# One kernel, one change: the up projection of a hybrid decoder step by Strassen's algorithm from its fourth slab on

## What was changed

From the fourth slab on (19 of 22) a slab is treated as a 2 x 2 block problem: inner dimension in two halves, tokens in two halves of 528, and the two branches as the two output blocks. Seven products replace eight, each over 4 inner tiles and in two pieces of 264 token columns: 7 x 2 x 4 x 3 = 168 matmuls in a slab. Four token combinations are made once and split into float16 parts. For each slab VectorE forms the weight combinations, ScalarE writes seven high parts and GpSimd seven low parts. The results of the products are combined by ScalarE and VectorE. The buffers for this take the place of stored h tiles, so 11 of the 22 tiles go to DRAM and are read back at the start of the down projection. At the start of the kernel the lookup tables come first and in two transfers instead of eight, the token columns come in eight pieces instead of four, the first slab's high part is written straight from its float32 form, and its low part is made by VectorE in two halves instead of by GpSimd in one piece.

```diff
...
+UP_PLAIN = 3
+TH2, TC = TOK // 2, TOK // 4
+HKEEP, HSPILL = 8, 11
...
+UP_PRODUCTS = (("a", "x11"), ("d", "t3"), ("c", "t1"), ("b", "t2"), ("a", "x21"), ("d", "t4"), ("c", "x22"))
+UP_GROUPS = ((0, 2), (2, 4), (4, 6), (6, 7))
+UP_BANKS = (("b", "dve"), ("a", "act"), ("d", "dve"), ("c", "dve"))
...
+def up_weight(c, k):
+    if c in (0, 1, 4, 5):
+        return 512 * (c - c % 4) + 2 * P * k + (P if c % 4 == 0 else 0)
+    return 512 * c + P * k
...
         if f < UP_EARLY:
             b.add(("col", SL_UP + f, 0, 2), "act")
             cols(SL_UP + f, (1,), by=("act", "dve"))
+        elif f < UP_PLAIN:
+            cols(SL_UP + f, by=("act", "dve"))
         else:
-            cols(SL_UP + f, by=("act", "dve"))
+            for name, by in UP_BANKS:
+                for n in range(2):
+                    b.add((name + "up", f, n), by)
+            b.last_of_slab[SL_UP + f] = len(b.by) - 1
...
-        HB = [MX0 + TOK * f if f < 8 else G0 + TOK * (f - 8) for f in range(FT)]
+        UP0 = G0 + TOK * HSPILL
+        HB = [G0 + TOK * h_slot(f) for f in range(FT)]
...
+                f = w - SL_UP - 5
+                if 0 <= f - HKEEP < HSPILL:
+                    sp.wait_ge(hl_ready, f + 1)
+                    sp.dma_start(hd[f - HKEEP], arena[:, HB[f]:HB[f] + TOK]).then_inc(h_out, 16)
                 load_slab(w)
-            sp.wait_ge(cn_ready, FT)
...
+            def reload(q, f0, fn, at):
+                sp.dma_start(words(at, fn, TOK), hd[f0:f0 + fn].rearrange("f p n -> p f n")).then_inc(h_in[q], 16)
             sp.wait_ge(filled, plan.last_of_slab[SL_DN - 1] + 1)
+            sp.wait_ge(h_out, 16 * HSPILL)
+            reload(0, 0, 5, MX0)
+            load_slab(SL_DN + 3)
+            reload(1, 5, 3, MX0 + 5 * TOK)
+            sp.wait_ge(hl_ready, FT)
+            reload(2, 8, HSPILL - 8, UP0)
             sp.wait_ge(x1_out, 16 * (TQ + 1))
-            sp.wait_ge(hl_ready, FT)
...
-            for f in range(FT):
+            for f in range(UP_PLAIN):
...
                     cols(SL_UP + f)
...
+            def up_products(f):
+                i = f - UP_PLAIN
+                wh, wl = UWH[f % 2], UWL[f % 2]
+                for c, (name, rhs) in enumerate(UP_PRODUCTS):
+                    xh, xl, k0, t0 = moving[rhs]
+                    if c in (0, 2, 4):
+                        pe.wait_ge(uw_lo, 3 * i + c // 2 + 1)
+                    if c == 6:
+                        pe.wait_ge(slab_lo, SL_UP + f + 1)
+                    if i == 0 and c == 1:
+                        pe.wait_ge(t3_lo, 1)
+                    if i == 0 and c in (2, 3, 5):
+                        pe.wait_ge(t_lo, (1, 2, None, 3)[c - 2])
+                    for n in range(2):
+                        if c < 4:
+                            b = open_bank(pe, (name + "up", f, n))
+                        else:
+                            b = bank((name + "up", f, n))
+                            pe.wait_ge(part_read, 6 * i + 2 * (c - 4) + n + 1)
+                        s = slice(t0 + TC * n, t0 + TC * n + TC)
+                        for k in range(4):
+                            w = slice(up_weight(c, k), up_weight(c, k) + P)
+                            mm(b[:, 0:TC], wh[:, w], xh[:, k0 + k, s], c < 4 and k == 0, False)
+                            mm(b[:, 0:TC], wh[:, w], xl[:, k0 + k, s], False, False)
+                            last = mm(b[:, 0:TC], wl[:, w], xh[:, k0 + k, s], False, k == 3)
+                        last.then_inc(part_filled if c < 3 else filled, 1)
+            for f in range(UP_PLAIN, FT):
+                up_products(f)
...
+            def token_hi(q):
+                act.wait_ge(t3f_ready if q == 2 else tf_ready, 1 if q == 2 else (1, 2, None, 3)[q])
+                act.activation(TH[q], TF[(0, 1, 2, 0)[q]], ACT.Copy).then_inc(t3_hi if q == 2 else t_hi, 1)
...
+            def up_scale(f):
+                w = SL_UP + f
+                act.wait_ge(slab_in[w % NSTAGE], 16 * (w // NSTAGE + 1))
+                act.activation(STG[w % NSTAGE], STG[w % NSTAGE], ACT.Copy, scale=WSC).then_inc(slab_scaled, 1)
+            def up_hi(f):
+                act.wait_ge(sums_ready, f - UP_PLAIN + 1)
+                for g, (c0, c1) in enumerate(UP_GROUPS):
+                    if f < UP_PLAIN + 2:
+                        act.wait_ge(filled, plan.last_of_slab[SL_UP + 2 * (f - UP_PLAIN)] + 1)
+                    elif g == 0:
+                        act.wait_ge(part_filled, 6 * (f - UP_PLAIN - 2) + 4)
+                    else:
+                        act.wait_ge(filled, plan.number(("bdc"[g - 1] + "up", f - 2, 1)) + 1)
+                    ins = act.activation(UWH[f % 2][:, 512 * c0:512 * c1], up_source(f, g), ACT.Copy)
+                    ins.then_inc(uw_hi if g < 3 else slab_hi, 1)
...
+            for f in range(UP_PLAIN, FT):
+                i = f - UP_PLAIN
+                if i:
+                    act.wait_ge(q_ready, 2 * i)
+                for k, (name, dst) in enumerate((("a", UQ1), ("d", UQ7), ("c", UQ5))):
+                    if i and k == 1:
+                        act.wait_ge(c22_ready, i)
+                    for n in range(2):
+                        act.wait_ge(part_filled, 6 * i + 2 * k + n + 1)
+                        act.activation(dst[:, TC * n:TC * n + TC], bank((name + "up", f, n))[:, 0:TC], ACT.Copy,
+                                       scale=UN).then_inc(part_read, 1)
+                if f + 2 < FT:
+                    up_scale(f + 2)
+                if i:
+                    up_silu(f - 1)
+                act.wait_ge(hl_ready, f - 1)
+                for n in range(2):
+                    b = wait_job(act, ("aup", f, n))
+                    act.activation(HF[:, f % 2, TC * n:TC * n + TC], b[:, 0:TC], ACT.Copy, scale=UN).then_inc(freed["act"], 1)
+                if i:
+                    up_hh(f - 1)
+                if f + 2 < FT:
+                    up_hi(f + 2)
+                elif f + 2 == FT:
+                    split(SL_DN)
+            split(SL_DN + 1)
+            up_silu(FT - 1)
+            up_hh(FT - 1)
+            for w in range(SL_DN + 2, SL_DN + NRING):
+                split(w)
             for w in range(SL_DN + NRING, NSLAB):
                 split(w)
...
+            def token_sum(q, terms):
+                ins = dve.scalar_tensor_tensor(TF[q], terms[0][0], 1.0, terms[0][1], ALU.mult, ALU.subtract)
+                for x, op in terms[1:]:
+                    link(ins)
+                    ins = dve.scalar_tensor_tensor(TF[q], TF[q], 1.0, x, ALU.mult, op)
+                ins.then_inc(tf_ready, 1)
...
+            def up_sums(f):
+                w, st = SL_UP + f, STG[(SL_UP + f) % NSTAGE].rearrange("p (k n) -> p k n", n=SLAB)
+                a21, a22, a11, a12 = (st[:, 4 * q:4 * q + 4, c:c + P] for c in (0, P) for q in range(2))
+                s1, s2, s4 = (US[:, 512 * q:512 * q + 512].rearrange("p (k n) -> p k n", n=P) for q in range(3))
+                dve.wait_ge(slab_scaled, w + 1)
+                if f > UP_PLAIN:
+                    dve.wait_ge(slab_lo, w)
+                link(dve.scalar_tensor_tensor(s1, a21, 1.0, a22, ALU.mult, ALU.add))
+                link(dve.scalar_tensor_tensor(s2, s1, 1.0, a11, ALU.mult, ALU.subtract))
+                dve.scalar_tensor_tensor(s4, a12, 1.0, s2, ALU.mult, ALU.subtract)
+                link(dve.scalar_tensor_tensor(a21, a11, 1.0, a21, ALU.mult, ALU.subtract))
+                dve.sem_inc(sums_ready, 1)
...
+            quarter = lambda a, k, t: a[:, 4 * k:4 * k + 4, TH2 * t:TH2 * t + TH2]
+            token_sum(0, ((quarter(XH, 0, 1), quarter(XH, 0, 0)), (quarter(XL, 0, 1), ALU.add), (quarter(XL, 0, 0), ALU.subtract)))
+            dve.wait_ge(tf_ready, 1)
+            token_sum(1, ((quarter(XH, 1, 1), TF[0]), (quarter(XL, 1, 1), ALU.add)))
+            for f in range(UP_PLAIN):
                 w, u = SL_UP + f, UPB[:, f % 2, :]
                 if f >= 2:
...
                     ins.then_inc(freed["dve"], 1)
-                dve.wait_ge(hh_ready, f + 1)
-                if f == 8:
-                    dve.wait_ge(x1_out, 16 * (TQ + 1))
-                dve.scalar_tensor_tensor(HL[f], HF[:, f % 2, :], XS, HH[f], ALU.mult, ALU.subtract).then_inc(hl_ready, 1)
+                up_hl(f)
+                if f == 0:
+                    token_lo(0, 0, 1)
+                    up_sums(UP_PLAIN)
+                if f == 1:
+                    token_lo(1, 1, 2)
...
+            def up_h(f):
+                dve.wait_ge(silu_ready, f + 1)
+                emptied(dve, ("cup", f, 1))
+                emptied(dve, ("aup", f, 1))
+                h = HF[:, f % 2, :]
+                dve.scalar_tensor_tensor(h[:, 0:T], SIL[:, 0:T], 1.0, h[:, 0:T], ALU.mult, ALU.mult)
+                hs = h[:, T:TOK].rearrange("p (b t) -> p b t", t=NT)
+                dve.scalar_tensor_tensor(hs, sampled_up_shifted(SIL), 1.0, hs, ALU.mult, ALU.mult).then_inc(h_ready, 1)
+            for f in range(UP_PLAIN, FT):
```

(166 more changed lines are left out.)

92 lines of the change are left out of this document (61 added, 31 removed).

## The program it belongs to

```python
D_MODEL = 1024; SEQ = 1024; DEC_BATCH = 8; DEC_SEQ = 4; D_FF = 11 * D_MODEL // 4
...
proj = x @ w_in
...
x = layer_norm(DEEPNORM_ALPHA * x + mix, ln1_g, ln1_b)
up = x @ ffn_w_up
u_conv, u_lin = up[..., :D_FF], up[..., D_FF:]
padded = jnp.concatenate([conv_prev.astype(up.dtype), u_conv], axis=1)
conv = sum(padded[:, j:j + T] * ffn_conv_w[j] for j in range(CONV_W)) + ffn_conv_b
h = jax.nn.silu(conv) * u_lin
x = layer_norm(DEEPNORM_ALPHA * x + h @ ffn_w_down, ln2_g, ln2_b)
```

## Where the time went without the edit

| | before |
|---|---|
| median time, 3 runs | 1707.56 us (1707.27 to 1714.22) |
| profiled execution: its time, its span | 1713.04 us, 1711.3 us |
| TensorE (PE) busy | 1600.2 us, 94% |
| VectorE (DVE) busy | 929.2 us, 54% |
| ScalarE (ACT) busy | 665.8 us, 39% |
| GpSimd (POOL) busy | 337.5 us, 20% |
| mean granted TensorE clock | 0.955 |

### Profiler output for the unedited kernel

How to read it: one execution, slowest core, us unless ns; L and a number is a source line. 1 busy time by engine, 2 the same in 40 slices (tenths; PEclk the granted TensorE clock), 3 DMA queues, 4 the chain that set the end, 5 groups by cost and what they waited for, 6 DMA issues and landing times.

```text
span 1711.3 us, 39992 instructions
## 1 busy us (share of the span) xinstructions
PE 1600.2 (94%) x17211; PEld 1160.9 (68%) x17211; DVE 929.2 (54%) x2152; ACT 665.8 (39%) x1145; POOL 337.5 (20%) x209
## 2 busy tenths in 40 slices
PE   6899999979899788988879999999999999999998
PEld 4486666645667566766658866666666666888887
DVE  3699999985767557777532954333333333000046
ACT  4733222114677545666463143333333333211110
POOL 3322111012210211121113022222222222111100
PEclk9999999988999788899889999999999999999999
DMA  8123121333511203010122212111111110511001
GB/s 298 47 75 125 51 92 52 101 134 118 180 53 29 60 18 111 23 41 3 53 112 79 112 65 75 50 50 50 50 50 50 50 50 30 200 50 51 26 26 77
DMA packets 50370, 126.85 MB, mean 74 GB/s; under 512 B 17426, under 2 KB 24338, under 8 KB 42354
## 3 DMA queue, kind: packets, MB, share of 16 engines
q1 hardware_dynamic: 49106, 123.23, 21.2%
q0 software_dynamic: 1088, 1.05, 0.2%
HBM read 100.49 MB, written 23.77 MB: 73 GB/s over the span
## 4 chain that ended last, share of the span: by engine, by line
PE 70%; DVE 21%; ACT 4%; issue 3%; SPq 2%; DMA 1%; DVEq 0%; ACTq 0%
PE bank L2294 66%; DVE arena L2698 12%; PE bank L2457 2%; DVE arena L2718 1%; PE bank L1031 1%; PE bank L976 1%; DVE arena L2734 1%; DVE arena L2658 1%; SPq L924 1%; DVE arena L2716 1%; DVE arena L2719 1%; ACT L1405 1%; DVE arena L1648 0%; DVE arena L2712 0%; PE bank L1911 0%
## 5 line engine op out<-in xcount | busy, mean ns | idle before, releaser
L2294 PE MATMUL bank<-arena 64*64 64x64 f32 (+11 forms) x16504 | 1515.9, 288 | 91.7 <-ACT arena L1378 17.7
L2294 PEld LDWEIGHTS bank<-arena 128*128 128x128 f16 (+7 forms) x16504 | 1083.5, 123 | 523.1 <-issue 133.3
L2810 POOL TENSOR_TENSOR arena<-arena 128x2048 f16<-128x2048 f32 x53 | 216.0, 4078 | 775.0 <-ACT arena L2500 762.5
L2698 DVE TENSOR_SCALAR_CACHE_REDUCE arena<-arena 128x384 bf16<-128x384 f32 (+6 forms) x231 | 196.9, 917 | 1.2
L2499 ACT ACTIVATE arena<-arena 128x2048 f16<-128x2048 f32 x53 | 100.7, 1901 | 167.2 <-PE bank L2294 144.0
L2098 DVE TENSOR_SCALAR arena<-arena 128x1072 f32<-128x1072 f32 x22 | 26.5, 1205 | 172.7 <-issue 165.6
L2516 ACT ACTIVATE arena<-bank 128x352 f32<-128x352 f32 x72 | 33.2, 463 | 189.0 <-PE bank L2294 189.0
L1782 POOL TENSOR_TENSOR arena<-arena 128x512 f32<-128x512 f32 x40 | 54.7, 1377 | 258.4 <-PE bank L2294 127.7
L2500 ACT ACTIVATE arena<-arena 128x2048 f32<-128x2048 f32 x53 | 100.5, 1896 | 0.0
L2110 DVE SCALAR_TENSOR_TENSOR arena<-bank,arena 128x352 f32<-128x352 f32 (+1 forms) x66 | 33.5, 513 | 111.3 <-PE bank L2294 84.5
L2837 POOL TENSOR_TENSOR arena<-arena 128x512 f32<-128x512 f32 (+1 forms) x32 | 38.5, 1206 | 199.6 <-DVE arena L2767 116.0
(11 more groups left out here) (265 smaller groups left out, 1137.7 us busy)
## 6 DMA issues: line engine op xcount, KB each, us to landing
arena<-slabs SPq DMA_DIRECT2D x53, 1024.0 KB, 5.0
arena<-kcache SPq DMA_DIRECT2D x32, 256.0 KB, 2.9
arena<-vcache SPq DMA_DIRECT2D x32, 256.0 KB, 3.1
prw<-arena SPq DMA_DIRECT2D x42, 176.0 KB, 1.9
arena<-xt SPq DMA_DIRECT2D x4, 1056.0 KB, 8.4
x1d<-arena SPq DMA_DIRECT2D x8, 512.0 KB, 2.6
arena<-x1d SPq DMA_DIRECT2D x1, 4096.0 KB, 13.1
y<-arena SPq DMA_DIRECT2D x8, 512.0 KB, 2.6
```

What stands on the lines that cost most here:

```text
L2294: return nc.tensor.matmul(out, lhsT, rhs, start=start, stop=stop, skip_group_check=True)
L2698: last = dve.tensor_scalar(junk, a, s, None, op, ALU.add, accum_out=cnt[:, k:k + 1])
L2810: pool.tensor_tensor(WL[r].rearrange("p a b -> p (a b)"), STG[s], WH[r].rearrange("p a b -> p (a b)"), ALU.subtract).then_inc(slab_lo, 1)
```

## Measured

Faster: a run takes 1.3% less time than it did.

| | before | after |
|---|---|---|
| median time, 4 runs each | 1708.14 us (1707.27 to 1714.22) | 1687.85 us (1683.9 to 1692.59) |
| profiled execution: its time, its span | 1713.04 us, 1711.3 us | 1685.17 us, 1683.4 us |
| mean granted TensorE clock | 0.955 | 0.955 |

The ratio of after to before is 0.987, with a 95% interval of 0.9847 to 0.9893. The kernel became faster, by 20.3 us where 51 us were forecast, and the time lies above the forecast range.

The account below looks back on a forecast made before the run. The prediction took TensorE alone to set the pace where the change acts. From 1707.6 us it took 52 for the slabs, added 4 (entry) and 1 (exit), and took 4 (start): about 1657 us, range 1645 to 1684.

Parts of the forecast that it names:

- Gain of a slab: Up projection, 19 changed slabs: 168 matmuls at 110 ns take 18.5 us instead of 21.3, saving about 52 us.
- All fit: Changed slabs: VectorE's 13.3 us, ScalarE's 10.6 and GpSimd's 7.6 fit in 18.5 us, so TensorE stays full.
- The entry: Up projection's entry: token sums put 12 us on VectorE before its first convolution; banks cover most, a stall of about 4 us.
- The exit: Down projection's start: its first group, 23 us on on-chip tiles, outlasts reading back 11 tiles; 1 us charged.
- The start: Kernel start: half a low part and one token tile ready 5 us earlier than 16.75 us; 4 us reach the end.
- the strongest way to slower: Changed slabs: chain from ScalarE read to low parts does not fit; a slab takes 23 us, the kernel about 1740 us.

## Looking back

### Why the prediction was right about the direction and wrong about the size

The main cause: the products need four token combinations, which VectorE and GpSimd make at the entry of the up projection, once, at the same time. VectorE's work in front of its first convolutions grows by them, and the operations of the two engines hold each other up there. So VectorE frees the banks of the plain slabs too late; TensorE stops for 22.3 us and then runs some 8 us at half of the full clock. With all four combinations nearly left out, the kernel took 1657.4 us instead of 1687.9; with only GpSimd's part of them nearly left out, 1670.9 us.

- **Gain of a slab: mechanism right, size a little off.** The prediction took 18.5 us instead of 21.3, and put 52 us over 19 slabs into its sum (19 x 2.8 is 53). The traces show 18.90 and 21.48 us, 49 us. A matmul of 264 columns took 112.2 ns (891 in 100 us), not 110.
- **"All fit", the other engines' work in the middle of the stage is done under TensorE's: right, but with two of the three loads too low.** VectorE was counted with 13.3 us a slab, 70% of it, and is busy for 94%; GpSimd was counted with 7.6 us and is busy for 62%, 11.7 us; ScalarE was counted with 10.6 us and is busy for 55%, 10.4 us. The two that share a wait are too low, since each waits inside its operations for the other: two convolution steps of 1072 elements on VectorE took 2.96 us each on average between 1060 and 1340 us, against 1.34 us before. TensorE does not wait there, but VectorE is idle for only 6% of the time.
- **The entry: the step that failed.** "The token sums put 12 us on VectorE before its first convolution ... a stall of about 4 us." Five sums at the length that they have alone are 11.8 us (5 x 2.36), so the 12 us were right for VectorE by itself. Beside GpSimd's low part and its three sums they took 2.36, 8.50 for two, 6.23 and 6.23 us, and the copy behind them 4.17 us: 27.5 us. A second block of this work, for the fourth combination, stood before the products and got no price of its own ("and more later"). The stalls and the lower clock behind them came to 26.8 us by the traces, where 4 were charged; no term of the sum was for the clock. With GpSimd's part nearly left out and VectorE's work untouched, the two sums of 6.23 us fell to 2.36 us and the kernel took 1670.9 us, 17 us less. With the third combination made by VectorE, which so has more to do, it was no slower: 1682.2 us, and its first convolution ended 8.5 us earlier. So of the 30.5 us that the combinations cost in the medians, 17 came from GpSimd's part, which was not priced at all. The other 13.5 went with VectorE's and ScalarE's parts; those still met GpSimd's low parts of the weights (about 4.2 us a sum instead of 2.36), and the runs do not split what is left between own work and waiting.
- **The exit, where the down projection needs the tiles that went to DRAM: right.** One microsecond was charged, and TensorE has no wait there.
- **The start: wrong in size, and small.** With half a low part and one tile of tokens the first real matmul was expected 5 us earlier, and it came at 16.90 instead of 16.75 us. The reading was that it waited for GpSimd's 4.08 us low part and a wide VectorE piece. In the traces the chain of waits runs, before as after, through VectorE's eight copies of the bias tables, which end at 14.34 us before and 14.46 us after. Behind them stood the wide piece, 2.27 us, and now stand half a low part of 1.13 us and a narrow piece of 1.18 us: nothing is gained. The first slab's data also moved behind the tables: ScalarE begins on it at 10.03 instead of 6.22 us. The search passes of VectorE further on end 1.2 us earlier. No run isolated this part, so what it gives at the end is open; 1.2 us is an estimate from these two profiled executions.

The time lies 31 us above the forecast. By the medians 26.5 us of them are the entry (30.5 - 4), 3 the slab, and by the estimate 2.8 the start (4 - 1.2), less the 1 us that the exit did not take. By the traces the entry is 22.8 us (26.8 - 4), which would leave 4 us open; that is within the spread of the executions, of which the changed kernel's lie between 1683.9 and 1692.6 us.

The forecast named as the strongest way to slower a chain of reads, combinations and low parts that does not fit in a slab, with 23 us a slab. It would have shown as gaps in every slab. The trace has none behind the one in the fourth slab, the first of products, and a slab takes 18.90 us.

### What to carry to other kernels

Price a VectorE operation whose operands all lie on chip outside the banks by what GpSimd does in the same stretch, not by its length alone: such work on these two engines added up here instead of overlapping. A one-time preparation at the seam of two stages is dear, since it stands in front of the work that frees banks, while the steady state around it may have slack. Whether it can be made earlier is the first thing to look for; no run here tried that. When a stall vanishes upstream and the one behind it keeps its length, compare when TensorE goes on, not how long it stopped.

### What the runs showed of the hardware

In the changed kernel's entry VectorE's and GpSimd's operations took whole turns. GpSimd's sums of 2112 elements, about 4.05 us each from the end of VectorE's operation to their own (1024.01 - 1019.94 = 4.07), alternated with VectorE's of 2.36 us, and each showed as 6.2 to 6.3 us on the timeline. A VectorE copy of 16 elements, 0.17 us at other times, took 4.17 us behind one GpSimd sum. Operations of VectorE that read a bank and one operand on chip did not take part: two of 264 columns took 0.77 us in the middle of the stage while GpSimd was at its low parts (1205.79 us on the timeline), no more than the average of 0.42 us each. The Trainium skill has this in "SBUF — State Buffer", section "SBUF: two separate sides": the port pair that VectorE and GpSimd share is an exclusive lock for a whole instruction, for VectorE operations with two SBUF inputs, against a GpSimd operation that reads SBUF, or in a two-port mode. SBUF is the on-chip memory outside the banks. The trace agrees, with the 6.23 against 2.36 us.

The waiting is hidden in busy time. GpSimd's low parts of 1024 elements took 2.85 us on average in the middle of the stage, and VectorE shows 94% busy there, while no row says that either waited:

```profile
L2448 POOL TENSOR_TENSOR arena<-arena 128x1024 f16<-128x1024 f32 x44 | 124.2, 2846 | 67.4 <-ACT arena L2130 67.4
...
L2301 DVE SCALAR_TENSOR_TENSOR arena<-arena 128x1072 f32<-128x1072 f32 x14 | 41.5, 2964 | 0.5
L2299 DVE SCALAR_TENSOR_TENSOR arena<-arena 128x1072 f32<-128x1072 f32 x14 | 41.4, 2958 | 0.5
```

These are groups by form of after, 1060 to 1340 us, with the mean in nanoseconds behind the busy time. Before the change GpSimd took 4.07 us for 2048 elements, so 2.03 us for 1024, and a convolution step took 1.335 us; both are longer here. Near the end of the up projection, with no low part of GpSimd under way, the same two steps fell back to their old length:

```profile
1414.99 1.33 DVE L2299 SCALAR_TENSOR_TENSOR arena<-arena 128x1072 f32<-128x1072 f32 x1
1416.36 1.33 DVE L2301 SCALAR_TENSOR_TENSOR arena<-arena 128x1072 f32<-128x1072 f32 x1
```

Equal work with a longer mean is how this contention is seen.

TensorE's clock was the other surprise: after gaps of 4.4 and 16.8 us the granted clock was 0.50, 1.2 instead of 2.4 GHz, for the first 5.0 and 3.0 us of work. This added about 3.7 us to 22.3 us of waiting. Behind the gap of 1.1 us between them the clock was 1.00.
